# First modulation chunk issued on ScalarE's DMA queue in a fused decoder layer

### Which function is being tuned?

```python
mod = (jax.nn.silu(c) @ w_ada + b_ada)[:, None, :]          # w_ada: 1024 x 6144
sh_a, sc_a, gt_a, sh_f, sc_f, gt_f = jnp.split(mod, 6, axis=-1)
h = rmsnorm(x, g_mix) * (1.0 + sc_a) + sh_a
z = h @ w_in                       # latents and heads
...                                # two attention groups, w_out
x = x + gt_a * y
h = rmsnorm(x, g_ffn) * (1.0 + sc_f) + sh_f
x = x + gt_f * peer_ffn(h, ...)    # gathered expert rows
return rmsnorm(x, g_final)
```

### What does the change do?

Chunk 0 is issued by ScalarE's queue between `CONST` and `TABLE`; SyncE's queue goes from `XT` to chunk 1.

```diff
             sp.dma_start(XT[:], xT).then_inc(s_x, 16)
-            for m in range(ADA_FIRST // PAIR):
+            for m in range(1, ADA_FIRST // PAIR):
                 load_ada(m)
             sp.dma_start(W_C[:], w_ckv).then_inc(s_wc, 16)
...
             act.dma_start(CONST[:], const).then_inc(s_const, 16)
+            act.dma_start(ada_tile(0), w_ada[0]).then_inc(s_ada[ada_slot(0)[0]], 16)
             act.dma_start(TABLE[R_ROWS:R_ROWS + Q4, :], bias).then_inc(s_bias, 16)
             act.wait_ge(s_const, 16)
```

### What did one profiled run look like?

How to read it: one execution, slowest core, us unless ns; L and a number is a source line. 1 busy time by engine, 2 the same in 40 slices (tenths; PEclk the granted TensorE clock), 3 DMA queues, 4 the chain that set the end, 5 groups by cost and what they waited for, 6 DMA issues and landing times.

```text
span 261.0 us, 3220 instructions; the slowest of 8 cores (258.8 to 261.0 us)
## 1 busy us (share of the span) xinstructions
PE 166.8 (64%) x1331; PEld 93.7 (36%) x1331; DVE 107.6 (41%) x262; ACT 35.1 (13%) x81; POOL 38.6 (15%) x59
## 2 busy tenths in 40 slices
PE   0499838999999999979976793150505141422392
PEld 0264317778767445444544531020202010110150
DVE  0436338004001334632213998653444434353643
ACT  1504011211015122032010302000000000000020
POOL 2000000000000000000000186042415060626000
PEclk9996766888888888888877656555655565655576
DMA  6999999999999999999999999999999999999980
GB/s 153 311 334 326 320 306 370 345 326 337 331 338 350 281 282 329 340 340 337 332 350 334 339 343 348 347 332 321 319 332 347 345 339 325 340 343 335 327 289 21
DMA packets 11398, 83.26 MB, mean 319 GB/s; under 512 B 1268, under 2 KB 1524, under 8 KB 2680
## 3 DMA queue, kind: packets, MB, share of 16 engines
q1 hardware_dynamic: 6048, 49.29, 57.1%
q0 software_dynamic: 5184, 33.56, 38.0%
q10 hardware_dynamic: 152, 0.22, 0.4%
HBM read 82.93 MB, written 0.13 MB: 318 GB/s over the span
## 4 chain that ended last, share of the span: by engine, by line
PE 43%; DMA 43%; DVE 6%; issue 3%; POOL 2%; ACT 1%; POOLq 1%; SPq 0%; DVEq 0%
DMA G<-uv_tab,EXPERT 24%; PE PS L969 7%; PE PS L1046 7%; DMA G<-uv_tab,HALF_ROW 6%; DMA W_C<-w_ckv 5%; DMA W_PQ<-w_pq 4%; PE PS L953 4%; PE PS L1171 4%; DMA CONST<-const 3%; PE PS L900 3%; PE PS L914 2%; POOL G L412 2%; PE PS L1003 2%; PE PS L1105 2%; PE PS L887 2%
## 5 line engine op out<-in xcount | busy, mean ns | idle before, releaser
L1171 PE MATMUL PS<-G,WSEL 128*32 128x256 f32 x256 | 27.6, 599 | 60.4 <-DVE WSEL L864 59.5
L858 DVE CUSTOM_DVE_ANT_0 G<-G,PS 128x1024 f32<-128x1024 f32 x32 | 38.9, 1221 | 42.4 <-DMA G<-uv_tab,EXPERT 40.5
L412 POOL DMA_INDIRECT G<-uv_tab,EXPERT x28 | 28.7, 1023 | 118.9 <-DVE EXPERT L805 71.3
L1171 PEld LDWEIGHTS PS<-G,WSEL 128*32 128x32 f32 x256 | 10.4, 161 | 77.8 <-DVE WSEL L864 65.3
L969 PE MATMUL PS<-XT,W_MK 128*128 128x256 f32 x64 | 17.6, 440 | 0.0
L900 PE MATMUL PS<-ADA,SILUR 128*32 128x256 f32 x160 | 15.4, 533 | 3.0 <-DMA ADA<-w_ada 3.0
L1046 PE MATMUL PS<-W_MV,XT 128*128 128x512 f32 x32 | 17.3, 702 | 0.0
L969 PEld LDWEIGHTS PS<-XT,W_MK 128*128 128x128 f32 x64 | 14.0, 222 | 3.0 <-issue 0.5
L887 PE MATMUL PS<-CONST,SELV 32*128 32x256 f32 x16 | 7.4, 578 | 10.3 <-DVE SELV L583 10.3
L556 ACT ACTIVATE GE<-DOT 128x4 f32<-128x4 f32 x8 | 1.6, 205 | 88.3 <-DVE DOT L858 88.3
L403 POOL MEMSET QN<- 128x512 f32 x1 | 0.5, 524 | 75.0 <-PE PS L996 75.0
(11 more groups left out here) (230 smaller groups left out, 213.9 us busy)
## 6 DMA issues: line engine op xcount, KB each, us to landing
ADA<-w_ada SPq DMA_DIRECT2D x12, 1024.0 KB, 15.1
LATE_ADA<-w_ada SPq DMA_DIRECT2D x6, 1024.0 KB, 22.7
W_Q<-w_q SPq DMA_DIRECT2D x2, 2560.0 KB, 28.4
W_OUT<-w_out SPq DMA_DIRECT2D x2, 2048.0 KB, 20.8
SPARE_ADA<-w_ada SPq DMA_DIRECT2D x4, 1024.0 KB, 24.9
W_PQ<-w_pq SPq DMA_DIRECT2D x4, 1024.0 KB, 12.5
W_UQ<-w_uq SPq DMA_DIRECT2D x1, 2304.0 KB, 40.4
EARLY_ADA<-w_ada SPq DMA_DIRECT2D x2, 1024.0 KB, 18.5
```

The lines of the kernel that those rows point to most:

```text
L412: pool.indirect_dma_start(G[:, slot, :], None, uv_tab, bass.IndirectOffsetOnAxis(ap=EXPERT[:, pick:pick + 1], axis=0), bounds_check=EXPERT ...
L858: V.tensor_tensor_reduce(g, g, hrep, 1.0, 0.0, ALU.mult, ALU.add, DOT[:, pick:pick + 1]).then_inc(s_dot, 1)
L1171: ins = mm(PS[quarter(j), 4, 0:DQ], WSEL[:, b % 2, r, :], g[:, j * DQ:(j + 1) * DQ], start=(pick == 0), stop=(pick == SLOTS - 1))
```

### How fast was the old version?

| what | value |
|---|---|
| time, median of 3 (lowest to highest) | 261.04 us (260.53 to 261.55) |
| the profiled execution's own time, and its span | 262.76 us, 261.0 us |
| spans of the 8 cores | 258.8 to 261.0 us |
| busy: TensorE / VectorE / ScalarE / GpSimd | 64% / 41% / 13% / 15% |
| transfers of the core | 83.26 MB, mean 319 GB/s |
| chain that ended last, by engine | PE 43%, DMA 43%, DVE 6%, issue 3% |

### What happened to the run time?

Change in run time: +1.1%.

| | before | after |
|---|---|---|
| time, median of five executions (lowest to highest) | 261.04 us (260.53 to 261.55) | 264.14 us (263.58 to 265.31) |
| ratio to before, with its 95% interval | 1 | 1.0108 [1.0079, 1.0138] |
| the profiled execution's own time, and its span | 262.76 us, 261.0 us (core 3) | 264.47 us, 262.6 us (core 4) |
| first product with chunk 0, mean of 8 cores | 12.4 us | 15.8 us |
| issue of `W_C`, mean of 8 cores | 24.3 us | 28.3 us |

The change made the kernel slower by about 1.1%. The profiled execution of before was itself 1.7 us above the median of its kernel, so the two traces lie only 1.7 us apart (264.47 against 262.76 us). The stage by stage means over all eight cores are safer than a comparison of the two slowest cores.

The account below looks back on a forecast made before the run. The prediction took the stream of weights, up to W_C's landing, to bound the stretch of the change. It added 0.3 us of slip at W_C: 261.04 + 0.3 = 261.3 us, range 259.6 to 263.2 us.

Parts of the forecast that it names:

- The stream of weights bounds this stretch: Up to W_C's landing at 39.9 us: bytes ahead stay the same, so landing does not move while transfer engines never run dry.
- The two queues take turns: Early loads: queues alternate packet by packet, so chunk 0 starts when XT is done but shares the engines with chunk 1.
- Chunk 0 lands near 14.6 us and TensorE falls 1.4 us behind: Start of weight use: at 2.6 us a chunk, chunk 0 lands near 14.6 us, where TensorE wants it at 13.2 us.
- Most of that is hidden by chunk 5: Refills, chunks 6 and 7, slip 1.4 us; chunk 5, still on its way, hides most, and 0.3 us reaches W_C's landing.
- The other side: First 9 us: both queues move more, stream lands up to 2 us earlier, 259.2 us; faster by over 0.5%: 0.20.
- The full bubble as a bad case: TensorE's wait for chunk 0: bubble of 1.4 us or more gives 262.5 us; slower by over 0.5%: 0.28.

### Why was the prediction wrong?

The main cause of the outcome is a hole in the stream of weights between about 26 and 31 us. The refills of the five-tile ring are issued only when TensorE has used the tile. With chunk 0 late, TensorE was late, the refills were late, and the 16 transfer engines ran out of issued work. Their rate from 24 to 32 us fell from 345 to 252 GB/s in the mean of eight cores, and the first projection started at 40.8 instead of 38.4 us. The missing 93 GB/s over 8 us are 0.75 MB, which at the 340 GB/s of a busy stretch is 2.2 us, an estimate close to the 2.4 us measured. When two of the refills were given tiles of their own, so that they need not wait, TensorE stayed as late (15.6 us) but the rate was 338 GB/s, the projection started at 38.5 us, and the time was 1.0021 [0.9988, 1.0053] of the kernel before instead of 1.0108 [1.0079, 1.0138].

Point by point:

- **The stream of weights bounds this stretch, and its bytes do not change: right.** The prediction made it depend on the transfer engines never running dry. That condition was the whole question, and it did not hold.
- **The two queues take turns, so chunk 0 arrives together with chunk 1: right.** On core 4 they landed 15.7 and 15.5 us after issues at 1.18 and 1.17 us. The Trainium skill, "DMA: Bandwidth & Descriptors", section "Queues, rings and completion order", says that each transfer engine goes round its queues a packet at a time; the two landings agree with it.
- **Chunk 0 lands near 14.6 us and TensorE falls 1.4 us behind: this is the term that was mis-sized, by more than half.** The 1.4 us rested on 2.6 us a chunk, and that on a misread row: the 18.5 us on core 3, read as the landing of the last of five early chunks, was that of the fourth, chunk 3, for the trace of that core has no landing of chunk 4. Before, on core 4, the last one landed 21.1 us after an issue at 4.0 us, which is 16.5 us after `XT` (8.6 us) or 3.3 us a chunk. Two chunks of that size after `XT` at 9.4 us give 16.0 us. Measured, chunk 0 landed at 16.8 us on core 4; the last 0.8 us were not traced. In the mean of the cores TensorE began 3.4 us later (15.8 against 12.4 us), and `W_C` was issued 4.0 us later (28.3 against 24.3 us).
- **"Most of that is hidden by chunk 5", so only 0.3 us reaches `W_C`: this step failed with it.** It took most of the slip as hidden without working out a reserve. The reserve is the time between the issue of the next refill and the moment when what is already issued has been carried; a slip beyond it is passed on. Before, on core 3, refills went out at 24.73 and 26.43 us and the engines stayed busy; after, on core 4, the same two were issued from 28.07 us, when the engines had stopped at about 27 us, and they were still at 131 GB/s in the slice from 30 us. A slip of 3.4 to 4.0 us cost 2.4 us at `W_C`, so by subtraction the reserve covered 1.0 to 1.6 us. On these figures the slip of 1.4 us that was forecast would have cost 0 to 0.4 us, and the 0.3 us might have been right; that slip wasn't tried.
- **The other side (both queues together move more in the first 9 us): no.** The rate in the first 9 us was 202 GB/s before and 200 after, and in the first 24 us 280 and 281, means of eight cores. (The sum of that case, up to 2 us below 261.04 us, is 259.0 and not 259.2 us.) The Trainium skill, "DMA: Bandwidth & Descriptors", section "Issuing engines are not separate DMA queues", says that issuing from several engines saves only the time of the issue; the rate agrees with it.
- **The full bubble as a bad case, 262.5 us: the mechanism was named, and its size was too small,** because it took over the slip of 1.4 us. The time of 264.14 us lay above the whole range, 259.6 to 263.2 us.

The misread row shows in the landings of the chunks issued from 3.3 to 5 us, to which chunk 2 counts on core 3, as its issue lasted that long. First core 3, with three issues but two landings, then core 4, with two of each, both before the change:

```profile
DMA to landing us min/median/max: 16.6/17.6/18.5
```

```profile
DMA to landing us min/median/max: 18.1/19.6/21.1
```

It was not the second queue. With all chunks on SyncE's queue as before, and TensorE only made to wait for chunk 1 as well, the same hole opened (241 GB/s) and the kernel took 1.0104 [1.0040, 1.0168] of its time. It was not TensorE's own lateness either, as the run with tiles of its own kept that and lost nothing that could be measured.

A third kernel, the change with TensorE summing the squares before it takes chunk 0, closed the hole too (344 GB/s) but gave back only a part of the time, 1.0047 [1.0007, 1.0086]. The same order in the kernel before cost 1.0078 [1.0054, 1.0102] by itself. At `W_C` that order came 0.8 us late; most of the rest fell on cores with a mean granted clock below 0.73, and why is open.

In the two profiled executions the lateness shrank on the way: 2.4 us at the first projection, 1.0 us at the first product of a later projection, with the weights `W_PQ` (132.7 to 133.7 us in the mean), 1.0 us at the last sum. Part of this is the granted clock. Before, four cores (2 to 5) had a granted clock of 0.81 in the 80 to 100 us stretch and carried only 297 to 309 GB/s. Below is core 4 in this stretch (duration; busy time of PE, PEld, DVE, ACT, POOL; granted clock; transfer share; GB/s), first before, then after the change (1.00 is the level of 2.4 GHz throughout; 0.81 is a mean between the two levels, 1.2 and 2.4 GHz):

```profile
80.00:100.00 20.00, 20.00 (x94) 10.54 (x93) 5.01 (x12) 4.85 (x12) 0.00 (x0) 0.81 0.94 300
```

```profile
80.00:100.00 20.00, 20.00 (x98) 10.02 (x97) 5.23 (x13) 3.73 (x11) 0.00 (x0) 1.00 0.99 341
```

After the change all eight cores had a clock of 1.00 and 337 to 342 GB/s there. On the four cores with a clock of 1.00 from 60 to 80 us in both traces, the 2.0 us at the first projection were still 2.2 us at `W_PQ` and 1.5 us at the last sum. In a repeat of the change two cores were at 0.81 again.

Counted over all executions, eight cores in each, such cores were rarer where the stream had a hole. A granted clock below 0.73, as a mean over the span, was found in 4 of 72 cases with the change and in none of 32 in the kernel before with TensorE made to wait, but in 191 of 560 in the kernels without a hole. The lateness of the change may so have been partly made good in the mean of the cores; no run separates the two. In the repeat of the change, cores at 0.73 or more took 258.3 us before and 260.6 us after, 2.3 us apart, which fits the 2.2 us lost there at the first projection. The median times, 2.7 to 3.1 us apart, are the measure of the change.

### What carries over to other kernels?

Where a ring of buffers feeds a stream that is always busy, ask of a late arrival not whether it is needed soon, but which later issues wait behind its use. Then compare their new time with the moment at which all that is already issued will have been carried. Here a first piece that was put on a second queue gained nothing in bandwidth and shared its turn with the next piece, so both came when only the second came before. Two refills that did not wait for a release were enough to make the stream proof against a consumer some 3 us late.

### What was not expected of the hardware?

The sum of the squares (16 products) took 4.7 us in the mean of the cores before (4.2 to 5.5 us) and 5.4 us after (4.4 to 5.8 us), with a granted clock of 1.00 from 10 to 20 us after the change and 0.91 to 1.00 before. It was 5.4 us too in the kernel before with the extra tiles, where TensorE was not late. In the changed kernel with the extra tiles it was 5.0 us. So about 0.6 us of the 4.0 us by which `W_C` was issued later, what the late start leaves, goes with products that ran longer, and no run here shows why they do.
